# The norms of a two-block model: x turned by products with a diagonal, in place of a scaled copy and transposes

### Which function is being tuned?

```python
def rmsnorm(x, g):
    xf = x.astype(jnp.float32)
    y = xf * lax.rsqrt(jnp.mean(xf * xf, axis=-1, keepdims=True) + EPS)
    return (y * g.astype(jnp.float32)).astype(x.dtype)
...
h = rmsnorm(x, norm_mix_g[l])
proj = h @ w_in[l]
```

### Which lines change?

The scaled copy of x is no longer made. `norm_unit` multiplies the 128x128 identity by the 128 reciprocal roots of a token tile, which gives a matrix with these numbers on its diagonal, in a new SBUF tile `rstd_diagonal`. `pe_norm` forms each turned tile as a product of the tile of x itself (stationary operand) and that matrix: x^T times the diagonal is the turned and scaled tile. Where there were two signals per token tile there is one, and the counts follow. In the setup VectorE now waits for the identity's load.

```diff
-    "setup": {"rstd_ready": 2, "xn_ready": 4},
+    "setup": {"rstd_ready": 2, "xn_ready": 2},
...
+        self.rstd_d = sb("rstd_diagonal", 2 * P)
...
+def rstd_diag(m, tt):
+    return m.rstd_d[:, tt * P:(tt + 1) * P]
...
 def norm_unit(dve, m, s, tt):
 
     dve.wait_ge(m["rstd_ready"], m.at("rstd_ready", 2 * s + tt + 1))
-    for half in range(2):
-        c = piece(m, tt, half)
-        dve.tensor_scalar(h_temp(m)[:, c], m.x[:, c], stat(m, tt, 3), None, ALU.mult).then_inc(m["xn_ready"], 1)
+    dve.tensor_scalar(rstd_diag(m, tt), m.const("ident"), stat(m, tt, 3), None, ALU.mult).then_inc(m["xn_ready"], 1)
...
-            if b % 2 == 0:
-                pe.wait_ge(m["xn_ready"], m.at("xn_ready", 4 * s + 2 * tt + b // 2 + 1))
+            if b == 0:
+                pe.wait_ge(m["xn_ready"], m.at("xn_ready", 2 * s + tt + 1))
             for t in (2 * b, 2 * b + 1):
                 at = (t % 2) * T + tt * P
-                mm = pe.transpose(m.bank(plan, f"{name}_{b}")[:, at:at + P], h_temp(m)[:, tt * D + t * P:tt * D + t * P + P],
-                                  m.const("ident"))
+                mm = pe.matmul(m.bank(plan, f"{name}_{b}")[:, at:at + P], m.x[:, tt * D + t * P:tt * D + t * P + P],
+                               rstd_diag(m, tt), start=True, stop=True)
...
 def vec_setup(dve, m):
     dve.memset(m.small[:, 0:1], EPS).then_inc(m["eps_ready"], 1)
+    dve.wait_ge(m.loaded[1], 16)
     norm_unit(dve, m, 0, 0)
     norm_unit(dve, m, 0, 1)
```

More of the change, by code:

```diff
@@ L169, in ends @@
         if self.kind == 1 and self.l == LAYERS - 1:
-            c["xn_ready"] = 4
+            c["xn_ready"] = 2
         return c
 ENDS = {
-    "setup": {"rstd_ready": 2, "xn_ready": 4},
+    "setup": {"rstd_ready": 2, "xn_ready": 2},
     1: {"a_mla": 8, "a_ret": 8, "a_sb": 8, "comb_ready": 4, "cos_done": 6, "cqn_ready": 5, "csq_ready": 3, "down_used": 17,
@@ L180 @@
          "sb_z": 8, "scored": 24, "softplus_done": 14, "sum_ready": 4, "turned": 8, "uH_ready": 16, "uL_ready": 16,
-         "u_ready": 16, "x_ready": 8, "xn_ready": 8, "y_copied": 12, "y_high": 6, "y_low": 6, "y_ready": 2, "yrstd_ready": 2,
+         "u_ready": 16, "x_ready": 8, "xn_ready": 4, "y_copied": 12, "y_high": 6, "y_low": 6, "y_ready": 2, "yrstd_ready": 2,
          "ysq_ready": 2},
-    "final": {"rstd_ready": 2, "x_ready": 4, "xn_ready": 4},
+    "final": {"rstd_ready": 2, "x_ready": 4, "xn_ready": 2},
     2: {"a_copied": 8, "conv_diag": 2, "conv_exp": 2, "conv_log": 1, "conv_normed": 2, "conv_rstd": 1, "conv_sq": 1,
@@ L189 @@
          "sum_ready": 8, "temp_act": 12, "temp_vec": 12, "top": 12, "turned": 8, "uH_ready": 22, "uL_ready": 22, "ws_ready": 1,
-         "x_added": 12, "x_ready": 12, "xn_ready": 12, "y_copied": 4, "z_ready": 4, "z_rstd": 5, "z_sq": 4},
+         "x_added": 12, "x_ready": 12, "xn_ready": 6, "y_copied": 4, "z_ready": 4, "z_rstd": 5, "z_sq": 4},
 }
```

### Where does the old version spend its time?

One profiled execution on the slowest core, in us unless ns is written; L12 is line 12 of the kernel. 1 busy time (PEld: TensorE's weight loads), 2 busy tenths in 40 slices (PEclk: granted clock), 3 DMA queues, 4 the chain that ended last, 5 costly groups with the idle time before them and its releaser, 6 DMA issues.

```text
span 2021.4 us, 33260 instructions
## 1 busy us (share of the span) xinstructions
PE 1956.5 (97%) x13792; PEld 1763.1 (87%) x13792; DVE 1447.8 (72%) x1930; ACT 1151.8 (57%) x1814; POOL 43.4 (2%) x32
## 2 busy tenths in 40 slices
PE   7999999999999999999999999899999999989999
PEld 7898888888989887888799988699989998868998
DVE  5757788888565888988756589665576657977555
ACT  6358755445436865454655566655565556666554
POOL 0100000000010000000000000000000100000000
PEclk9999999999999999999999999999999999999999
DMA  7453378996554356999455542265546554334553
GB/s 279 140 216 114 108 278 314 386 386 239 185 188 146 105 178 256 385 397 365 173 182 191 186 163 92 96 200 186 185 158 206 187 188 160 116 121 147 187 188 125
DMA packets 56164, 409.55 MB, mean 203 GB/s; under 512 B 6608, under 2 KB 6992, under 8 KB 7888
## 3 DMA queue, kind: packets, MB, share of 16 engines
q1 hardware_dynamic: 46512, 330.23, 46.1%
q10 hardware_dynamic: 9504, 77.21, 9.5%
HBM read 406.37 MB, written 1.05 MB: 202 GB/s over the span
## 4 chain that ended last, share of the span: by engine, by line
PE 79%; DVE 14%; ACT 4%; issue 2%; DMA 1%; DVEq 0%; ACTq 0%; SPq 0%
PE bank L580 25%; PE bank L582 24%; PE bank L581 24%; DVE weights_low L405 4%; ACT weights_high L383 1%; DVE work L2366 1%; DVE work L1475 1%; DVE scratch L1403 1%; DMA raw_weights<-in_stream 1%; DVE work L536 1%; DVE h_low L547 1%; PE bank L915 1%; DVE work L1563 0%; DVE scratch L1558 0%; ACT weights_high L384 0%
## 5 line engine op out<-in xcount | busy, mean ns | idle before, releaser
L405 DVE TENSOR_TENSOR weights_low<-raw_weights,weights_high 128x1024 fp32r<-128x1024 f32 x608 | 728.3, 1237 | 367.4 <-ACT weights_high L383 360.5
L580 PE MATMUL bank<-h_high,weights_high 128*128 128x256 f32 x3024 | 857.6, 284 | 16.2 <-DVE h_low L547 11.1
L582 PE MATMUL bank<-h_high,weights_low 128*128 128x256 f32 x3024 | 844.8, 279 | 0.0
L581 PE MATMUL bank<-h_low,weights_high 128*128 128x256 f32 x3024 | 844.6, 279 | 0.0
L383 ACT ACTIVATE weights_high<-raw_weights 128x1024 fp32r<-128x1024 f32 x296 | 313.9, 1060 | 621.9 <-PE bank L582 587.1
L580 PEld LDWEIGHTS bank<-h_high,weights_high 128*128 128x128 f32 x3024 | 567.9, 188 | 38.6 <-issue 16.1
L581 PEld LDWEIGHTS bank<-h_low,weights_high 128*128 128x128 f32 x3024 | 567.7, 188 | 2.9 <-issue 0.5
L582 PEld LDWEIGHTS bank<-h_high,weights_low 128*128 128x128 f32 x3024 | 568.3, 188 | 0.0
L384 ACT ACTIVATE weights_high<-raw_weights 128x1024 fp32r<-128x1024 f32 x296 | 309.5, 1046 | 0.0
L580 PE MATMUL bank<-weights_high,hidden_high 128*128 128x512 f32 x640 | 255.2, 399 | 11.9 <-ACT work L2190 10.4
L582 PE MATMUL bank<-weights_high,hidden_low 128*128 128x512 f32 x640 | 253.5, 396 | 0.0
(11 more groups left out here) (302 smaller groups left out, 1882.3 us busy)
## 6 DMA issues: line engine op xcount, KB each, us to landing
raw_weights<-in_stream SPq DMA_DIRECT2D x310, 1024.0 KB, 4.8
work<-in_ada ACTq DMA_DIRECT2D x64, 1152.0 KB, 9.0
consts<-in_consts SPq DMA_DIRECT2D x1, 2048.0 KB, 12.1
work<-in_row ACTq DMA_DIRECT2D x2, 836.0 KB, 5.4
x<-in_x SPq DMA_DIRECT2D x1, 1024.0 KB, 4.9
out_x<-x SPq DMA_DIRECT2D x4, 256.0 KB, 2.0
gain_row<-in_final SPq DMA_DIRECT2D x1, 512.0 KB, 12.7
vec<-in_vec SPq DMA_DIRECT2D x1, 169.0 KB, 12.1
```

The costliest lines, as they stand in the source:

```text
L405: dve.tensor_tensor(low[:, c], raw[:, c], high[:, c].bitcast(F32), ALU.subtract).then_inc(m.raw_done[plan.index[name] % RAW], 1)
L580: pe.matmul(out, aH, bH, start=start, stop=False, skip_group_check=True)
L581: pe.matmul(out, aH, bL, start=False, stop=False, skip_group_check=True)
L582: return pe.matmul(out, aL, bH, start=False, stop=stop, skip_group_check=True)
```

### How long did it take before?

| what | value |
|---|---|
| median of 3 executions | 2021.77 us (2020.95 to 2023.06) |
| profiled execution, device time | 2023.36 us |
| its span, first to last instruction | 2021.4 us |
| mean granted TensorE clock of the span | 0.996 |
| busy: TensorE / weight loads / VectorE / ScalarE / GpSimd | 97% / 87% / 72% / 57% / 2% |
| DMA | 409.55 MB, 203 GB/s mean |

### Faster or slower?

About level: a run takes 0.24% more time than it did.

The changed kernel takes 2027.03 us (median of 16 executions, 2024.73 to 2029.56), the kernel before 2021.96 us (16 executions, 2019.65 to 2024.47): +5.07 us, a ratio of 1.0024 with a 95% interval of 1.0017 to 1.0031. It is slower, and the interval excludes no change.

A forecast was written before the change was run, and what follows sets the result against it. TensorE held 79% of the chain of waits, but idled at the norms behind ScalarE and VectorE. Nine norms 5.1, setup -0.5: +4.6; on the median 2021.77, less 0.3 for full clock at 980 us: 2026.1 us, range 2022.5 to 2029.5.

The forecast's parts named there:

- Two records a product, loads hidden: TensorE in the norms: 16 records per tile in place of eight, 0.112 us apart, weight loads hidden.
- B: Rival: weight loads of plain products not hidden, spacing 0.19, +18 us, 2040; chance 0.05.
- C: Rival: each product is one record, costing TensorE nothing; 2019 us; chance 0.02.
- The diagonal: VectorE in the norms: one 128x128 diagonal takes 287 ns; a scaled half row took 482 ns.
- Five norms of the second kind, +0.41 each: Norms at 1173, 1305, 1498, 1692, 1824 us: TensorE late for the second tile, bank 0 later; 2.05 us together.
- Two before the feed-forward, +0.47 each: First-kind blocks, norms at 300 and 784 us: bank 0 of the second tile full later; 0.94 us together.
- 494 us, +0.93: First kind, second layer, first norm: modulation sums queued behind each tile's turns hold the second tile, +0.93 us.
- 980 us, +1.15: Norm between the two blocks: clock at 1.2 GHz slows the first records, bank 0 full 1.15 us later.
- The setup, -0.5: First norm and first weights: products in place of turns raise the clock earlier, -0.5 us; between -1.1 and +0.7.
- A: Rival: clock rises as early as 11.4 us and is full at 980: +2.9 us, no measurable change; chance 0.45.
- D: Rival: more activity in the norms keeps the clock from falling later too; 2019 to 2022 us; chance 0.03.

The follow-up runs named there:

- e7: The changed kernel with identity products added in TensorE's idle times (setup, 977 us, mixing stages): 2025.47 us, ratio 1.0009 to the kernel before.
- e6: The kernel before with identity products added in TensorE's idle times (setup, 977 us, mixing stages): 2021.63 us, ratio 0.9990.
- e10: The changed kernel, unchanged, profiled once more: 2026.98 us, ratio 1.0020 to the kernel before.
- e1: The changed kernel with every product of x and the diagonal issued twice: 2049.69 us, ratio 1.0125 to the kernel before.
- e2: The changed kernel with products for the first token tile only, the second scaled and transposed as before: 2025.76 us, ratio 1.0009 to the kernel before.
- e5: The changed kernel with the first tile's diagonal made by ScalarE behind its root, not by VectorE: 2024.92 us, ratio 1.0001 to the kernel before.
- e9: The kernel before, unchanged, profiled once more: 2023.24 us, ratio 0.9995.
- e8: The kernel before with added identity products and the scaled copy in pieces of 256, 256 and 512 columns: 2020.94 us, ratio 0.9987.

### Why was the prediction right, and where it was not?

Forecast 2026.1 us (+4.3), measured 2027.03 (+5.07). Its steps:

- **Two records a product, loads hidden.** 320 records, 0.114 us apart over a block where 0.112 was said. Rivals B (0.19) and C (one record) are out.
- **The diagonal.** 284 to 290 ns; 287 was said. The 0.6 us per tile that VectorE wins goes into idle time, as said.
- **Five norms of the second kind, +0.41 each:** +0.42 at 1305 us; segments +0.41 in the profile after, +0.43 in e7 against e6, and about +0.4 in e10 (one of the two corrected). e1 and e2 move it with the records as the working says, and e5 takes most of it away by an earlier start.
- **Two before the feed-forward, +0.47 each:** +0.48 at 300 us.
- **494 us, +0.93:** +1.04. The same wait behind the sums; the term was a tenth too small.
- **980 us, +1.15:** +1.13 with the clock at its half level. In e10 against e9 the clock is full there in both, and the distances are 1.16 and 1.08: +0.08, where the working gave 0.03. So the place costs 0.1 or 1.1, by the execution. Of the nine profiled executions without added products three show the clock low there (the first of each kernel, and e5), so the full clock is the usual case, and the 0.3 taken off for it was too little. The change makes this place hang on the clock: low instead of full costs the changed kernel 1.2 (its segment behind 982 us, first execution against e10: 194.81 and 193.62) and the kernel before at most 0.2.
- **The setup, -0.5:** this step failed. The products were to bring the clock up sooner. In the one profiled pair they seemed to (14.3 us instead of 16.9), and the setup still came out level, as the 32 slow records delayed the first weights by as much. The working for a rise at 14.1 gave -0.5; it let the weights begin right behind the last turn, at about 14.8, and they began at 15.44, since the first product came 0.15 us and the rise 0.2 us later and the low half of the first bank later still. e9 then showed an early rise in the kernel before as well. Five executions (two of the kernel before, three with products) put the term near 0, or +0.2, with half a microsecond of scatter.

  The Trainium skill says (TensorE: Matmul & The Clock Gate, "Part 4: PE-mode transpose"; its figures are for bf16, the turns here are float32) that transposes do not count as activity for the clock. This case does not bear that out: e9's clock rose after transposes alone. That products bring the rise sooner on average is neither shown nor excluded: the six executions with products for the first tile and none added rose between 12.0 and 14.5 us, the kernel before at 16.9 and between 12.8 and 14.4.

**The account of the profiled pair.** 5 x 0.42 + 2 x 0.48 + 1.04 + 1.13 = 5.2, setup 0. The span grew by 4.3. Of the 0.9 between, 428 more quick products explain -1.9 (4.4 ns each); the low stretch at 1274 us, 6.8 us long in place of 3.4, +0.9 (its segment is 1.41 longer, 0.42 of it the norm and 0.05 missing quick products); the segment behind 1692 us another +0.4, after its some 210 more quick products and its norm. That leaves 0.3 without a name. So the agreement of the profiled pair's +4.3 with the forecast's is partly luck, and so is that of the forecast itself: 0.5 too low for the setup and up to 0.8 too high for the 980 us place come close to cancelling. The terms of the other eight norms are what was right. By three comparisons the change costs 5.1 (16 executions each), 3.4 between medians (e10; 4.0 by its ratio of 1.0020) and 3.8 us (e7 - e6), around the 4.2 (980 us at full clock) to 5.2 that the terms give.

**The rivals.** A needed 1.1 from the setup that no run shows; its other half, the full clock at 980 us, does occur and is the usual case. In size it is not far off: its cases of +1 to +4 us end where e10's and e7's differences lie, and only the first comparison's interval (+3.4 to +6.3) stands mostly above. D is out: in the profile after the clock is low at 1260, 1274 and 1793 us. In e6, with products added for it, the low time went down by some 8 us and the time by 2.

### What carries over to other kernels?

Before work is moved between engines to save time on one, look at which engine ends the chain at that place: here VectorE's 12 us were idle time, and TensorE's doubled records were not. A float32 product in place of a transpose costs twice the records, which shows only where a queue has a second tile right behind the first; what helps is an earlier start of the first piece (e5; in e8 by 0.13 us a norm). And for an effect of 0.2%, compare distances between two rows around the place, in segments that the known scatter doesn't touch, rather than whole spans.

### What was not expected of the hardware?

- A 256-column product has two paces, 117.8 and 113.4 ns from start to start at a granted clock of 1.00. A stretch of them, often 46, 166 or 282 long, keeps one; between executions of the same program the number of quick ones goes from 680 to 934 (before) and from 1108 to 925 (after). 4.4 ns on 400 products are 1.8 us, nearly half of what this change does.
- The granted clock's low stretches come, go and double (3.4 or 6.8 us) from one execution to the next of one program: at 980 us in the first execution of the kernel before, not in e9. Low time can cost little: at 980 us at most 0.2 us for 3.4 us at half the clock, in the kernel before.
- In the setup of the kernel before the clock rose at 16.9 us or before 14.4, with the same instructions. The granted clock of the rows reads 1.00 there all the while; the low level shows in the spacing alone.
